# Output projections with tokens on partitions, turned back by products with a diagonal

## The edit

The output projections take 128 tokens of the activations as the stationary operand and 512 output features of the weights as the moving one. Each of the eight units of a part now holds a quarter of the k tiles for one half of the features, and all token tiles (six or four) are accumulated in a PSUM bank each over four units. VectorE adds a bank to y (tokens on partitions) when its last product is done. ScalarE squares y and sums along the free axis. VectorE makes a diagonal matrix from the reciprocal root; products of y with it scale y and turn it back to features on partitions in PSUM, from where VectorE adds it to the residual in one operation in place of two. Some of the next sublayer's sums of squares are issued between these products. Weights are laid out to match.

```diff
+def out_ks(KT, j):
+    n = [KT // 4 + (x < KT % 4) for x in range(4)]
+    return range(sum(n[:j]), sum(n[:j + 1]))
...
+    def y_groups(post):
+        groups = []
+        for hi, (a, z) in enumerate(post):
+            per = SEQ // (z - a)
+            for m in range(0, DT, per):
+                groups.append((hi, a, z, list(range(m, m + per)), (0, 1, 2, 3, 7)[len(groups) % 5]))
+        return groups
...
             def last_out_units(sub, u):          # ScalarE
-                for m in range(DT - 1):
-                    act.wait_ge(unit_done, u + m + 1)
-                    high_part(u, 0, m + 2)
-                    act.wait_ge(psum_read, pr + m + 1)
-                    act.wait_ge(sq_added, sq + m - 1)
-                    act.activation(SQ[:, m % 2, 0:T], Y[:, m, 0:T], ACT.Square).then_inc(sq_ready, 1)
...
+                for j in range(DT - 1):
+                    act.wait_ge(unit_done, u + j + 1)
+                    high_part(u, 0, j + 2)
+                    if j in (4, 5):
+                        for t in range((j - 4) * (T // 256), (j - 3) * (T // 256)):
+                            act.wait_ge(bank_read, yb + t + 1)
+                            y_square(t, 0, SEQ, 0)
                 for hi, (a, z) in enumerate(sub["post"]):
...
+                    for t in range(a // P, z // P):
+                        act.wait_ge(bank_read, yb + T // P + t + 1)
+                        y_square(t, SEQ, D, 3)
+                    act.wait_ge(ytot_ready, b["ph"] + hi + 1)
+                    act.activation(ST[:, 1, a // P:z // P], ST[:, 0, a // P:z // P], ACT.Sqrt, scale=1.0 / D,
                                    bias=col("eps")).then_inc(yroot_ready, 1)
...
+            def y_diag(sub, hi):                 # VectorE
...
+                dve.wait_ge(yroot_ready, sub["in"]["ph"] + hi + 1)
+                step(dve.reciprocal(ST[:, 2, a // P:z // P], ST[:, 1, a // P:z // P]))
+                dve.tensor_tensor(DG[:, a // P:z // P], col("ident", 0, P).unsqueeze(1).broadcast_to([P, n, P]),
+                                  ST[:, 2, a // P:z // P].unsqueeze(2).broadcast_to([P, n, P]), ALU.mult).then_inc(ydiag_ready, 1)

             def post(sub, b, after):
-                    dve.wait_ge(yrow_ready, b["ph"] + hi + 1)
-                    for m in range(DT):
-                        step(dve.tensor_tensor(Y[:, m, a:z], Y[:, m, a:z], PS[:, 3, SEQ * hi:SEQ * hi + z - a], ALU.mult))
-                        dve.scalar_tensor_tensor(XT[:, m, META + a:META + z], Y[:, m, a:z], mod_col(l, 3 * s + 2, m, int(a >= SEQ)),
-                                                 XT[:, m, META + a:META + z], ALU.mult, ALU.add).then_inc(resid_ready, 1)
+                for g, (hi, a, z, ms, bk) in enumerate(sub["groups"]):
+                    dve.wait_ge(yt_ready, b["yt"] + g + 1)
+                    for x, m in enumerate(ms):
+                        dve.scalar_tensor_tensor(XT[:, m, META + a:META + z], PSF[:, bk * SEQ + x * (z - a):bk * SEQ + (x + 1) * (z - a)],
+                                                 mod_col(l, 3 * s + 2, m, int(a >= SEQ)), XT[:, m, META + a:META + z],
+                                                 ALU.mult, ALU.add).then_inc(resid_ready, 1)
...
+            def y_add(T, t, i, u, bd, first):
...
+                if first:
+                    return dve.tensor_copy(y, bank(t))
+                return dve.tensor_tensor(y, y, bank(t), ALU.add)
...
                 with dve.Fori(0, 2) as i:
                     for j in range(4):
...
+                        if j == 3:
+                            for t in range(T // P):
+                                y_add(T, t, i, u, bd, first).then_inc(bank_read, 1)
                         if j < mods[2]:
                             mod_tile(mods[0] + j, mods[1] + j, i * mods[2])
...
+            def out_unit(u, i, j, src, T, KT, yb, ready, cap):    # TensorE
+                s, n, ks = (u + j) % 2, T // P, out_ks(KT, j % 4)
+                half = i if j < 4 else j // 4
+                pe.wait_ge(w_split, i * 4 + (u + j + 1))
+                for t in range(n):
+                    if j % 4 == 0:
+                        pe.wait_ge(bank_read, half * n + (yb + t + 1 - n))
+                    for c, k in enumerate(ks):
+                        if t == 0:
+                            pe.wait_ge(v_split, ready + min(k, cap - 1) + 1)
+                        for n_, (wp, xp) in enumerate(((0, 0), (1, 0), (0, 1))):
+                            ins = pe.matmul(bank(t), src[:, xp, k, t * P:t * P + P],
+                                            SPL[:, s, wp, 4 * c:4 * c + 4].rearrange("p k m -> p (k m)"),
                                             start=k == 0 and n_ == 0, stop=k == KT - 1 and n_ == 2)
...
+                    if j % 4 == 3 and t < n - 1:
+                        ins.then_inc(bank_done, 1)
+                ins.then_inc(unit_done, 1)
+
+            def out_units(u, src, T, KT, entry, ready, yb, cap=DT):
+                for semaphore, value in entry:
+                    pe.wait_ge(semaphore, value)
                 with pe.Fori(0, 2) as i:
                     for j in range(4):
-                        unit(u, i, j, src, T, KT, [entry[j], (psum_read, i * 4 + (pr + j - 3))],
-                             ready=ready if j == 0 else None, cap=cap)
+                        out_unit(u, i, j, src, T, KT, yb, ready, cap)
+
+            def last_out_units(sub, u, src, KT, entry, ready, cap=DT):
...
+                for j in range(DT):
+                    out_unit(u, 0, j, src, T, KT, sub["yb"], ready, cap)
...
+                for g, (hi, a, z, ms, bk) in enumerate(groups):
+                    pe.wait_ge(ydiag_ready, b["ph"] + hi + 1)
...
+                    for x, m in enumerate(ms):
+                        for o in range(a, z, P):
+                            c = bk * SEQ + x * (z - a) + o - a
+                            ins = pe.matmul(PSF[:, c:c + P], Y[:, o // P, m * P:m * P + P], DG[:, o // P], start=True, stop=True)
+                    ins.then_inc(yt_ready, 1)
+                    if after is not None and g >= 5:
+                        entry_sum(after, 0, g - 5)
...
             def ffn(sub, b):
...
                     entry = [(silu_ready, silu - 1), (silu_ready, silu), (v_ready, e - 1), (v_ready, e)]
...
-                    entry = [(psum_read, pr - 3 + j) for j in range(4)]
+                    entry = [(bank_read, yb)] * 4
```

More of the change, by code:

```diff
@@ L117, in build @@
     a_y = at[0]
-    Y = place("y_acc", [P, DT, T1], F32)
+    Y = place("y_tok", [P, T1 // P, D], F32)
     FC = place("four_dft", [P, 2, 4, SEQ], F32, a_y)
@@ L132, in build @@
     SQ = place("squares", [P, 2, T1], F32, a_t + 6144)
+    DG = place("rstd_diag", [P, T1 // P, P], F32, a_t + 12288)
     FA = place("four_a", [P, 4, T1], F32, a_t + 6144)
@@ L242, in build @@
         sem("entry_sq_ready"), sem("entry_sums"), sem("entry_root"), sem("entry_root_cols"), sem("entry_recip"), sem("entry_rows"))
-    last_half, last_y, last_sq = sem("last_unit_half"), sem("last_y_half"), sem("last_sq_half")
-    ysum_ready, yroot_ready, yrec_ready, yrow_ready = (
-        sem("y_sums"), sem("y_root"), sem("y_recip"), sem("y_rows"))
+    bank_done, bank_read = sem("y_bank_done"), sem("y_bank_read")
+    ysq_ready, ytot_ready, yroot_ready, ydiag_ready, yt_ready = (
+        sem("y_squares"), sem("y_totals"), sem("y_root"), sem("y_diag"), sem("y_turned"))
     dve_step, act_step = sem("dve_step"), sem("act_step")
@@ L293, in build @@
     subs = subs[:stop]
-    n = dict(u=0, silu=PRIME, pr=PRIME, e=PRIME, q=0, sq=PRIME, xr=PRIME, att=0, out=0, tr=0, mix=0, eh=0, ph=0)
+    n = dict(u=0, silu=PRIME, pr=PRIME, e=PRIME, q=0, sq=PRIME, xr=PRIME, att=0, out=0, tr=0, mix=0, eh=0, ph=0, yb=6, bd=0, ys=0, yt=0)
     for idx, sub in enumerate(subs):
@@ L298, in build @@
         sub["in"] = dict(n)
-        n["sq"] += 7
+        sub["groups"] = y_groups(sub["post"])
+        n["yb"] += 2 * (sub["T"] // P) * (len(F_PARTS) if sub["kind"] == "ffn" else 1)
+        n["bd"] += 2 * (sub["T"] // P - 1) * (len(F_PARTS) if sub["kind"] == "ffn" else 1)
+        sub["yb"] = n["yb"] - 2 * (sub["T"] // P)
+        sub["bd"] = n["bd"] - 2 * (sub["T"] // P - 1)
+        n["ys"] += 2 * (sub["T"] // P)
+        n["yt"] += len(sub["groups"])
         n["ph"] += len(sub["post"])
@@ L307, in build @@
             n["e"] += 22
-            n["pr"] += 8 * len(F_PARTS)
         else:
             n["u"] += 24
-            n["pr"] += 24
+            n["pr"] += 16
             n["e"] += 8
@@ L562, in ffn @@
                 T = sub["T"]
-                u, e, silu, pr = b["u"], b["e"] + 16, b["silu"], b["pr"]
+                u, e, silu = b["u"], b["e"] + 16, b["silu"]
                 for part, (f0, nf) in enumerate(F_PARTS):
@@ L581, in ffn @@
                     else:
-                        last_out_units(sub, u, pr)
+                        last_out_units(sub, u)
                     u += 8
-                    pr += 8
```

(184 more changed lines are left out.)

## The computation

```python
def swiglu(h, w1, w2):
    gate, up = jnp.split(h @ w1, 2, axis=-1)
    return (jax.nn.silu(gate) * up) @ w2

def ffn_sublayer(h, m, sub, g_pre, g_post, w1, w2):
    shift, scale, gate = mods_of(m, sub)
    y = swiglu(modulate(rms_norm(h, g_pre[sub]), shift, scale), w1, w2)
    return h + MACARON_WEIGHT * gate * rms_norm(y, g_post[sub])
...
    o = jnp.concatenate([o_a, o_b, o_c], axis=-1) @ w_out
    x = x + gt * rms_norm(o, g_post[1])
```

## The kernel as it stood

| what | value |
| --- | --- |
| median of 3 runs | 3914.64 us (3908.05 to 3918.41) |
| profiled execution, its own time | 3906.81 us |
| its span | 3905.0 us |
| PE busy | 3665.4 us (94%) |
| DVE busy | 1802.4 us (46%) |
| ACT busy | 1204.8 us (31%) |
| POOL busy | 1034.4 us (26%) |
| mean granted clock of PE | 0.963 |

### One profiled run, no edit

How to read it: one execution, slowest core, us unless ns; L and a number is a source line. 1 busy time by engine, 2 the same in 40 slices (tenths; PEclk the granted TensorE clock), 3 DMA queues, 4 the chain that set the end, 5 groups by cost and what they waited for, 6 DMA issues and landing times.

```text
span 3905.0 us, 54768 instructions
## 1 busy us (share of the span) xinstructions
PE 3665.4 (94%) x21137; PEld 3046.4 (78%) x21137; DVE 1802.4 (46%) x2489; ACT 1204.8 (31%) x1817; POOL 1034.4 (26%) x419
## 2 busy tenths in 40 slices
PE   5999999988999999999999988889999899889998
PEld 3888887855788888788888776668888789689656
DVE  7565446157535342635353525751227544541134
ACT  3312123147231112331211323643223523321353
POOL 1332322200123332223333221034443133024301
PEclk9999999999999999999999998999998899889999
DMA  5333332110123222223233121023232122012201
GB/s 197 124 127 120 103 114 88 60 45 1 53 77 118 97 91 97 70 76 118 93 112 98 64 94 57 17 65 97 97 97 92 43 76 91 1 60 87 70 1 54
DMA packets 88282, 316.76 MB, mean 81 GB/s; under 512 B 10432, under 2 KB 11712, under 8 KB 87488
## 3 DMA queue, kind: packets, MB, share of 16 engines
q1 hardware_dynamic: 85056, 300.21, 23.3%
q10 hardware_dynamic: 3072, 14.40, 1.0%
HBM read 312.48 MB, written 2.10 MB: 81 GB/s over the span
## 4 chain that ended last, share of the span: by engine, by line
issue 65%; POOL 17%; PE 16%; ACT 1%; DVE 1%; POOLq 0%; DVEq 0%; ACTq 0%
POOL w_parts L485 17%; PE psum L1649 9%; PE psum L2017 1%; PE psum L2033 1%; PE psum L2042 1%; PE psum L1921 1%; PE psum L1951 0%; PE psum L1940 0%; PE psum L2021 0%; PE psum L1931 0%; ACT sb_weight L854 0%; PE psum L2056 0%; PE psum L1956 0%; POOLq L484 0%; ACT h_parts L512 0%
## 5 line engine op out<-in xcount | busy, mean ns | idle before, releaser
L1649 PE MATMUL psum<-h_parts,w_parts 128*128 128x512 f32 (+1 forms) x12264 | 2121.5, 335 | 54.3 <-POOL w_parts L485 14.7
L1649 PEld LDWEIGHTS psum<-h_parts,w_parts 128*128 128x128 f32 x12264 | 1864.3, 190 | 304.8 <-issue 47.5
L485 POOL TENSOR_TENSOR w_parts<-w_raw,w_parts 128x1024 fp32r<-128x1024 f32 x415 | 1034.2, 2492 | 2857.7 <-ACT w_parts L507 2857.7
L507 ACT ACTIVATE w_parts<-w_raw 128x1024 fp32r<-128x1024 f32 x415 | 440.0, 1061 | 2079.8 <-PE psum L1649 2067.8
L1649 PE MATMUL psum<-hidden_parts,w_parts 128*128 128x512 f32 x3570 | 655.0, 346 | 0.9 <-DVE hidden_parts L916 0.9
L1649 PEld LDWEIGHTS psum<-hidden_parts,w_parts 128*128 128x128 f32 x3570 | 562.8, 188 | 91.2 <-DVE hidden_parts L916 1.3
L1055 DVE TENSOR_TENSOR to_split<-silu_gate,psum 128x768 f32<-128x768 f32 (+1 forms) x88 | 78.1, 888 | 756.2 <-PE psum L1649 756.2
L1020 DVE SCALAR_TENSOR_TENSOR mod_ring<-mod_ring,cond_rows 128x1024 f32<-128x1024 f32 x128 | 254.4, 1987 | 0.0
L916 DVE TENSOR_TENSOR hidden_parts<-to_split,hidden_parts 128x768 f32 (+1 forms) x88 | 186.5, 2119 | 101.0 <-ACT hidden_parts L512 101.0
L1018 DVE SCALAR_TENSOR_TENSOR mod_products<-mod_ring,cond_rows 128x1024 bf16<-128x1024 f32 x128 | 164.3, 1284 | 18.5 <-DMA mod_ring<-modw_dram 17.0
L1601 PE MATMUL psum<-entry_squares,const 128*1 128x256 f32 (+1 forms) x192 | 81.3, 557 | 46.7 <-ACT entry_squares L546 46.3
(11 more groups left out here) (303 smaller groups left out, 2814.6 us busy)
## 6 DMA issues: line engine op xcount, KB each, us to landing
w_raw<-wu_dram SPq DMA_DIRECT2D x415, 512.0 KB, 3.5
mod_ring<-modw_dram SPq DMA_DIRECT2D x128, 512.0 KB, 4.1
na_bias<-rpb_dram ACTq DMA_DIRECT2D x6, 896.0 KB, 4.6
mod_first<-modw_dram SPq DMA_DIRECT2D x8, 512.0 KB, 7.6
mod_first_b<-modw_dram SPq DMA_DIRECT2D x8, 512.0 KB, 9.8
four_dft<-four_dram ACTq DMA_DIRECT2D x2, 2048.0 KB, 8.0
resid<-xT_dram SPq DMA_DIRECT2D x1, 2048.0 KB, 15.8
out_dram<-final SPq DMA_DIRECT2D x8, 256.0 KB, 2.2
```

The costliest lines, as they stand in the source:

```text
L485: pool.tensor_tensor(SPL[:, s % 2, 1], RAW[:, s % 2], SPL[:, s % 2, 0].bitcast(F32), ALU.subtract).then_inc(w_split, 1)
L507: act.activation(SPL[:, u % 2, 0], RAW[:, u % 2], ACT.Copy).then_inc(w_hi, 1)
L1649: ins = pe.matmul(PS[:, pair, PSO[a]:PSO[a] + z - a], SPL[:, s, wp, k], src[:, xp, k, t0 + a:t0 + z], start=k == 0 and n_ == 0, stop=k == ...
```

## Measured

New time over old: 1.0025, so close to no change.

The changed kernel took 3923.51 us (median of 20 runs, 3914.97 to 3931.53), the kernel before 3914.65 us (20 runs, 3899.31 to 3921.36). The ratio is 1.0025 with a 95% interval of 1.0016 to 1.0034: 9 us slower by the medians and 10 us by the ratio, where 9 us (3924 us) was forecast. The profiled execution after has a span of 3913.1 us beside 3905.0 us.

The account below looks back on a forecast made before the run. TensorE was taken as never idle inside a stage, with only stage boundaries bound by a VectorE, ScalarE and small-product chain. Terms -21 + 15 + 9 + 2 + 4 = +9 us beside 3914.6 gave 3924 us, range 3900 to 3945.

Parts of the forecast that it names:

- Wider products: Output projections over 768 tokens: 512-column products cost 340 ns where a mixed pair costs 352 ns; 1776 pairs, about 21 us less.
- Entry waits: First output unit waits for the last hidden product: TensorE stands still about 1.3 us, 12 times, 15 us more.
- Exit waits: Next gate unit waits until the last of six banks is added to y: about 1.1 us, 8 times, 9 us more.
- Weight split of the short units: In the last part, with 512 tokens, units of one or two k tiles no longer cover the weight split: 2 us more.
- Stage boundaries: Between stages, turning y and the next sums take 19 us in TensorE's queue against 14.7 us before; net 4 us slower.
- strongest way to the other side: At the boundaries, turning products hide under the scaling: 4 us gained each, entry waits half as long, giving 3888 us.

## Looking back

### Why the prediction was right

The main cause of the slower time is the entry wait: the first output unit waits for the last hidden product although none of the banks that it writes hold it. With that one wait eased the changed kernel took 3896.25 us, 0.9955 of the kernel before, where the change as made is at 1.0025. That is 27 us by the ratios (22 us by the medians), more than the whole loss of 9 to 10 us. The same waits, for the hidden product before the output units and for the last addition to y behind them, put into the kernel before made it 24 us slower (3935.36 us, ratio 1.0062). The prediction of 3924 us beside a measured 3923.51 us named this cause, but its exact hit is partly luck: four of its terms were off, in opposite directions, and some effects were not in it at all. Point by point:

- **Wider products, forecast 21 us less** (512 columns throughout in place of 512 and 256 in turn). Right in kind, as read from the traces. The ten output streams over 768 tokens took 625.4 us in the trace before and 608.4 us after; without 1.6 us of a fallen clock (next point) that is 18.7 us less. The forecast took 352 ns for a pair of 512 and 256 columns everywhere: the pair costs 354 ns in some sublayers before and 347.5 ns in another (68.00 and 66.72 us for 192 pairs). The products of 512 columns came as forecast: 341 ns for 768 columns, not 340.
- **Entry waits, forecast 15 us.** Right cause, too small. The trace shows 19.7 us in 12 waits, up to 1.8 us each where 1.3 us was forecast. What was missed is the time from the end of the hidden product to TensorE's next product: 0.54 us (202.00 to 202.54), where the forecast left less than 0.1 us for the signals. Each stop, at the entry and at the exit, also loses the 0.17 us by which streams overlap in the records, 3.4 us over all 20; the forecast left this out. And behind one of the entry waits the granted clock fell: 0.60 over the first 4 us, and the stream took 67.15 us where its like took 65.55 us. This did not stand in the forecast either.
- **Exit waits, forecast 9 us** (the next gate unit waits until the last bank is added to y). They are there, 8.8 us in 8 waits, but no cost of theirs can be measured: with them eased alone the kernel took 3922.39 us, a ratio of 1.003 beside 1.0025. In the changed kernel the gate streams behind this wait run at 173.7 ns for a product, and with it eased at 176.9 ns, 12.8 us more in three sublayers. The prediction did not see this.
- **Weight split of the short units, forecast 2 us** (TensorE waits for the split weights of units of one or two k tiles). 1.9 us in two waits; as forecast.
- **Stage boundaries, forecast 4 us slower** (turning y by products with the diagonal, with the next stage's sums between them). The queue was sized well: from the first turning product to the root of the next stage it takes 19.7 us (623.54 to 643.24) where 19 us was forecast, against 14.7 us from scaling to root before. But the turn starts 1.6 us after the last output product, where scaling started 4.9 us after it, so 3.3 us were won and not 1.5; and from root to first gate unit it takes 6.3 us, not 7.2. From last output product to first gate unit the four boundaries over 768 tokens differ by +0.9, +0.1, +0.9 and +0.8 us, and the two of 512 tokens by -4.2 and +0.3 us: 1.3 us less in all.

Together, in the two traces: -18.7 (wider products) - 4.5 (gate streams and input projections at other rates, 6.1 us less and 1.6 us more) + 19.7 + 1.6 (clock) + 8.8 + 1.9 - 0.9 (a wait of the last sublayer before, now gone) + 3.4 - 1.3 = +10.0 us. The second block starts 11.2 us later (2989.45 beside 2978.25), so about 1 us is not assigned. It then takes 3.1 us less in these two executions, though its code is the same; why is not known.

The prediction's strongest way to the other side, that the turning would hide under the scaling and gain 4 us at each boundary, did not happen: VectorE's saving is real, but TensorE's queue took its place. The turned products are no main cause of the loss either, since the kernel with the entry wait eased keeps them and is faster than before.

### What to carry to other kernels

When a loop's accumulators move to other PSUM banks, write its entry waits anew, bank by bank: a list of waits that was staggered over units becomes a barrier when all of it is put ahead of the first one. Here that barrier cost more (19.7 us of waits and 2 us of restarts in the trace) than the wider products gained (18.7 us). And before a wait is removed for its length, look at the rate of the stream behind it: the two can be worth the same.

### What was not expected of the hardware

- **One instruction stream, two rates.** Products of 512 and 256 columns in turn run for 66 to 136 us at about 177 or at 173.6 ns each, at a granted clock of 1.00, and keep the rate while streams of this kind follow each other without idle time (the whole first sublayer before at the slower, the whole third at the quicker). Behind a stream of 512 columns only, it was the slower rate 12 times in 12 without idle time between, and the quicker one 11 times in 12 with about 1.1 us of idle time. Behind a mixed stream a like wait (1.36 us) brought a gate stream at the quicker rate 1 time in 6. What sets the rate is left open; at 3.3 ns for 2016 gate and up products it is 6.7 us a sublayer of 768 tokens, of the size of the effects studied here.
- **Behind a wait of 1.8 us the clock sometimes fell.** Windows of the changed kernel behind the entry wait that ended at 1211.75 (us, busy time of PE, PEld, DVE, ACT and POOL with counts, granted clock, DMA share, GB/s):

```profile
1212.00:1216.00 4.00, 4.00 (x12) 3.14 (x12) 3.55 (x4) 0.19 (x1) 1.61 (x1) 0.60 0.31 73
1216.00:1220.00 4.00, 4.00 (x18) 3.27 (x18) 3.09 (x6) 0.00 (x0) 0.00 (x0) 0.98 0.54 189
```

TensorE stood still for 1.78 us and then worked for most of 4 us at 1.2 GHz: 12 products where 18 fit in the next 4 us. It came behind one of the changed kernel's 12 entry waits, behind three of 12 with the exit wait eased (streams of 67.15 to 67.19 us), and in no output stream of the two executions with the entry wait eased; each time cost 1.6 us. What decides it is open. Easing the entry wait gained 22 to 27 us in the runs and 19.4 us in the profiled executions; whether this makes up part of the difference is not shown.
- **A full stream's price.** At a granted clock of 1.00 these output products take 227.5 ns for 512 columns (65.5 us for 288). The Trainium skill (TensorE: Matmul & The Clock Gate, section "Wait — 56ns, not 53.3ns?") gives 215.7 ns from start to start for back-to-back products of 512 columns. The streams here, four-byte products with a new stationary operand for each one, do not reach it: from start to start none came below 226 ns. The cause is not shown by any run here.
- **The boundary's clock.** The same view of the boundary behind the first sublayer, the kernel before and then the changed one:

```profile
622.00:630.00 8.00, 7.95 (x57) 7.79 (x55) 3.74 (x13) 2.52 (x5) 1.33 (x2) 0.81 0.21 66
630.00:650.00 20.00, 15.84 (x46) 4.28 (x46) 18.98 (x35) 9.44 (x18) 1.03 (x1) 0.84 0.09 27
```

```profile
622.00:630.00 8.00, 6.46 (x50) 5.52 (x50) 7.09 (x12) 4.98 (x12) 2.20 (x1) 1.00 0.22 67
630.00:650.00 20.00, 19.35 (x97) 10.02 (x97) 9.39 (x18) 7.96 (x16) 0.17 (x1) 1.00 0.10 27
```

The mean of 0.81 and 0.84 is time at 1.2 GHz mixed with time at 2.4 GHz; in the changed kernel the turned products fill TensorE's pauses (19.35 of 20 us busy, not 15.84), and the clock stays at 2.4 GHz over both stretches (1.00). Some of the 0.9 us by which root to first gate unit became shorter may come from that; no run separates it.
